# A two-layer hybrid decoder step in float32: a fifth projection chunk in seven products, the softmax scale in TensorE's turn, and three smaller moves

## The chip, the core and the metric

The kernel runs on one core of a Trainium2 chip. The metric is the device time of one execution in microseconds (us). All arithmetic is float32. The core has five engines with instruction queues of their own, and semaphores order them: TensorE (PE in the profile, its weight loads PEld), VectorE (DVE), ScalarE (ACT), GpSimd (POOL) and SyncE (SP), which issues most DMAs.

## What is computed

Two decoder layers over 512 prompt tokens and 8 sampled tokens (520 columns). Each layer projects its input into heads for a sparse attention and for a retention, mixes them, and runs a feed-forward of width 4096.

```python
D_MODEL, SEQ, DEPTH, DEC_BATCH, PAST_LEN = 1024, 512, 2, 8, 256
HEAD_DIM, H_A, H_B, H_IDX, D_IDX, TOPK_MAX, D_FF = 64, 8, 8, 4, 64, 256, 4096
COL_SIZES = (W_A, W_A, W_A, H_IDX * D_IDX, D_IDX, H_IDX, W_B, W_B, W_B, W_B)
...
def trunk_layer(x, l, pos, mixer_a, s0, ...):
    h = rmsnorm(x, g_mix_pre[l])
    qa, ka, va, qi, ki, wi, qb, kb, vb, gb = project_mixers(h, w_in[l], pos)   # h @ w_in, then rope
    a = mixer_a(qa, ka, va, qi, ki, wi)
    b, S = retention_mixer(qb, kb, vb, gb, s0, g_ret[l])
    m = jnp.concatenate([a.reshape(B, T, W_A), b], axis=-1) @ w_out[l]
    x = x + rmsnorm(m, g_mix_post[l])
    f = jnp.square(jax.nn.relu(rmsnorm(x, g_ffn_pre[l]) @ w_up[l])) @ w_down[l]
    return x + rmsnorm(f, g_ffn_post[l]), ka, va, ki, S
...
def dsa_prompt(qa, ka, va, qi, ki, wi):        # per block of 128 queries
    sc = indexer_scores(qi_blk, ki, wi_blk)     # causal, -inf above the diagonal
    _, sel = lax.top_k(sc, topk)                # topk = 128 of 512 keys
    return sparse_attend(q_blk, gather_rows(ka, sel), gather_rows(va, sel), valid)

def sparse_attend(q, kg, vg, valid):
    s = einsum(q, kg) * HEAD_DIM ** -0.5
    p = jax.nn.softmax(where(valid, s, -inf), axis=-1)
    return einsum(p, vg)
```

## The kernel before, in words

**Projection.** `w_in` is worked in eight chunks, `c` = 0 to 7: the indexer's q, k and head weights (324 columns), then chunks of 512 columns: q of the attention (1), k (2), v (3), then q, k, gate and v of the retention (4, 5, 6, 7). The 512 prompt tokens are four tiles of 128, the 8 sampled tokens a fifth (`NT` = 4, `TILES` = 5). `project` (L817) does a chunk tile by tile: 8 contraction steps of 128x512 for each token tile (L838). `project_blocks` (L859) does the chunks listed in `BLOCKED` in another way: weights and input are cut into 2x2 blocks, and seven block products (numbers 1 to 7, in the order `BLOCKS` = 1, 0, 2, 6, 5, 7, 3, 4, where 0 is the sampled tokens) take the place of eight. A block product is 8 matmuls of 128x256 (L893). It needs sums of weight blocks (four per chunk, `weight_sum` on VectorE or `chunk_sum` on GpSimd), sums of input blocks (`first_sum_of`, `input_sum`), and sums of the products (`chunk_u2`, `chunk_u3`, `chunk_c22`, `chunk_c12`, `chunk_c21` on VectorE; `take_p1`, `take_p5`, `take_first`, `scale_quad` on ScalarE). Two PSUM banks take turns; a product waits until the bank's former content was read. In the kernel before, chunks 1, 4, 5 and 6 are done so; chunk 2 is done by tiles, and its tiles go through ScalarE's `evacuate` into a buffer `raw`, from which `rope` on VectorE makes the rotated keys.

**Work between the matmuls.** `project` and `project_blocks` call a function after each contraction step; it puts other TensorE work there by hand, as (part, step) pairs: `beside_k` for chunk 2, `beside_v` for chunk 3, and so on. A wait that isn't met there holds all of TensorE's queue.

**Selection.** `select_top` (L1920) finds the 128 highest scores of a query in 16 rounds of MAX8 and MATCH_REPLACE8 for blocks 1, 2, 3 (256, 384, 512 keys), and the sampled tokens' 64 in 8 rounds. Rounds are put between other VectorE work by hand; six of block 3's are kept for the attention (`late_rounds`).

**Attention of the prompt.** 32 pairs of query block and head are worked in 36 steps, between the matmuls of the end of chunk 4 and of chunks 5 and 6 (`ATT_BLOCKS`, `head_steps`). For a pair `j` in block `b`, TensorE makes the scores at step `j` or just before (L1038), VectorE masks them and finds the maximum (`masked_max`, L1939), ScalarE takes the exponential and its row sum (L1509), VectorE inverts the row sum (L1953) and multiplies the probabilities by it (L1956), TensorE transposes the b+1 blocks of 128x128 at step `j+3` (L1048), ScalarE copies them from PSUM (L1504), and TensorE multiplies by the values two steps later (L1025). Each engine goes through the steps in program order.

**Between the layers.** Layer 0's last outputs are squared on ScalarE (`square`, L1335) and added on GpSimd (`add_square`, L2503) into one row of partial sums, which `token_sums` (L784) reduces over the partitions on TensorE, by matmuls with one moving column, beside the first chunk of layer 1. The square roots (L1351, L1356) and VectorE's `token_scales` follow, and the chunk's tiles are scaled by them as they leave PSUM (`evacuate(0, ..)`).

## Time and profile before

| | before |
|---|---|
| median of 3 runs | 1544.49 us (1543.09 to 1544.61) |
| the profiled execution | 1544.89 us, its span 1543.1 us |
| busy share of the span: TensorE / weight loads / VectorE / ScalarE / GpSimd | 99% / 77% / 55% / 30% / 31% |
| chain that ended last | TensorE 89%, VectorE 7%, ScalarE 2% |

The span runs from the first to the last instruction; 1.8 us lie around it. A matmul's end is modelled in the trace, so that rows of one engine can overlap: how long a group took TensorE is read from its start to the start of the next. A row's bracket says how long the engine was idle before it, and who released it.

### The profile page before, as it was taken

How to read it: one execution, taken by the hardware profiler on the slowest of the kernel's cores; microseconds unless marked ns; L12 is line 12 of the kernel's file. 1: busy time of each engine (PE TensorE's matmuls, PEld its weight loads, DVE VectorE, ACT ScalarE, POOL GpSimd, SP SyncE). 2: the span in 40 equal slices, each digit the busy share in tenths (PEclk: the TensorE clock that was granted, in tenths of full speed). 3: DMA queues.
4: the chain of work that ended last, by engine and by line, in shares of the span. 5: the costliest groups of instructions: out<-in, count | busy, mean ns of one | idle time of the engine just before them, and what ended most of it. 6: DMA issues, size and time to landing. Idle time of an engine off the chain costs nothing.

```text
span 1543.1 us, 22165 instructions
## 1 busy us (share of the span) xinstructions
PE 1526.8 (99%) x8150; PEld 1187.7 (77%) x8150; DVE 853.2 (55%) x1724; ACT 461.5 (30%) x1069; POOL 484.9 (31%) x418
## 2 busy tenths in 40 slices
PE   8999999999999999999999999999999999999998
PEld 6556766688888888888865467667888888888887
DVE  6797896846652013332588979958466510133335
ACT  5322466125321003310253125551352300132101
POOL 0004301024653424344320052010347433244361
PEclk9999999999999999999999999999999999999999
DMA  6417311024332122212233272112143322322211
GB/s 210 157 55 246 110 56 55 8 81 140 134 111 104 58 110 82 83 59 105 66 104 109 86 243 83 56 57 80 35 140 133 109 82 78 114 82 82 83 55 56
DMA packets 52812, 150.42 MB, mean 97 GB/s; under 512 B 8250, under 2 KB 29506, under 8 KB 39394
## 3 DMA queue, kind: packets, MB, share of 16 engines
q1 hardware_dynamic: 45778, 140.52, 26.5%
q10 hardware_dynamic: 6928, 8.50, 1.6%
q8 instruction: 65, 1.06, 0.3%
q14 instruction: 41, 0.34, 0.1%
HBM read 139.79 MB, written 9.02 MB: 96 GB/s over the span
## 4 chain that ended last, share of the span: by engine, by line
PE 89%; DVE 7%; ACT 2%; issue 1%; DMA 0%; POOL 0%; SPq 0%; DVEq 0%; ACTq 0%; POOLq 0%
PE ps L1240 47%; PE ps L893 13%; PE ps L838 10%; PE ps L1178 7%; PE ps L1048 2%; PE ps L1038 2%; PE ps L813 1%; DVE x_feat L2074 1%; PE ps L1025 1%; PE ps L800 1%; DVE s_sb L2072 1%; DVE arena L2151 1%; PE ps L906 1%; PE ps L950 1%; DVE s_sb L2070 1%
## 5 line engine op out<-in xcount | busy, mean ns | idle before, releaser
L1240 PE MATMUL ps<-arena,wring 128*128 128x256 f32 (+1 forms) x1280 | 285.8, 382 | 0.3 <-DVE arena L2158 0.3
L1240 PEld LDWEIGHTS ps<-arena,wring 128*128 128x128 f32 x1280 | 243.0, 190 | 37.7 <-DVE arena L2158 1.1
L838 PE MATMUL ps<-wring,h_feat 128*128 128x512 f32 (+1 forms) x432 | 190.5, 580 | 0.0
L2520 POOL TENSOR_TENSOR wring<-wring,arena 128x512 f32<-128x512 f32 (+1 forms) x48 | 78.7, 1640 | 344.5 <-PE ps L1240 321.2
L1240 PE MATMUL ps<-h_feat,wring 128*128 128x256 f32 (+1 forms) x768 | 176.8, 382 | 1.0 <-DVE arena L2158 1.0
L1240 PEld LDWEIGHTS ps<-h_feat,wring 128*128 128x128 f32 x768 | 145.8, 190 | 23.3 <-DVE arena L2158 1.8
L838 PEld LDWEIGHTS ps<-wring,h_feat 128*128 128x128 f32 x432 | 77.9, 190 | 72.6 <-issue 68.1
L1240 PE MATMUL ps<-mix,wring 128*128 128x256 f32 (+1 forms) x512 | 120.1, 382 | 0.0
L1240 PE MATMUL ps<-arena 128*128 128x264 f32 x512 | 119.2, 386 | 0.0
L1178 PE MATMUL ps<-mix,wring 128*128 128x256 f32 (+1 forms) x512 | 115.0, 383 | 0.0
L2503 POOL TENSOR_TENSOR pt_sb<-pt_sb 128x256 f32<-128x256 f32 (+1 forms) x94 | 74.5, 792 | 121.3 <-ACT pt_sb L1335 118.4
L1240 PEld LDWEIGHTS ps<-arena 128*128 128x128 f32 x512 | 97.3, 190 | 16.4
L1240 PEld LDWEIGHTS ps<-mix,wring 128*128 128x128 f32 x512 | 97.3, 190 | 15.2
L1178 PEld LDWEIGHTS ps<-mix,wring 128*128 128x128 f32 x512 | 96.5, 190 | 14.6
L893 PE MATMUL ps<-wring,h_feat 128*128 128x256 f32 x384 | 95.7, 386 | 0.7 <-ACT arena L1416 0.7
L1571 ACT ACTIVATE arena<-arena 128x264 f32<-128x264 f32 (+1 forms) x96 | 40.4, 421 | 182.7 <-DVE arena L2158 134.5
L2520 POOL TENSOR_TENSOR arena<-wring 128x512 f32<-128x512 f32 (+1 forms) x48 | 79.4, 1654 | 36.8 <-DMA wring<-in_w_all 28.4
L1399 ACT ACTIVATE arena<-ps,rtok 8x128 f32<-8x128 f32 (+3 forms) x96 | 43.4, 452 | 129.5 <-PE ps L838 120.3
L893 PEld LDWEIGHTS ps<-wring,h_feat 128*128 128x128 f32 x384 | 69.1, 191 | 15.2 <-issue 6.1
L2520 POOL TENSOR_TENSOR wring<-wring 128x512 f32<-128x512 f32 (+1 forms) x48 | 79.4, 1654 | 3.8
L2520 POOL TENSOR_TENSOR arena<-arena,wring 128x512 f32<-128x512 f32 (+1 forms) x48 | 79.2, 1649 | 3.8
L2574 POOL COPY arena<-kTs 128x4 f32<-128x4 f32 x16 | 3.1, 191 | 217.4 <-ACT kTs L1637 202.7
(260 smaller groups left out, 2234.4 us busy)
## 6 DMA issues: line engine op xcount, KB each, us to landing
wring<-in_w_all SPq DMA_DIRECT2D x108, 1024.0 KB, 5.1
arena<-in_cache_k SPq DMA_DIRECT2D x32, 256.0 KB, 5.2
arena<-in_cache_v SPq DMA_DIRECT2D x32, 256.0 KB, 4.1
o_k_out<-arena ACTq DMA_DIRECT2D x2, 1024.0 KB
o_v_out<-arena ACTq DMA_DIRECT2D x2, 1024.0 KB
arena<-in_state SPq DMA_DIRECT2D x2, 1024.0 KB, 4.8
o_rets_out<-arena ACTq DMA_DIRECT2D x2, 1024.0 KB, 10.7
wring<-in_w_idx SPq DMA_DIRECT2D x3, 648.0 KB, 4.0
```

Source lines behind the costliest of these rows:

```text
L800: last = mm(ps[:, bank_of(0, t), 0:W_IDX], h_feat[:, k, token_cols(t)], wt, start=(k == 0), stop=(k == KD - 1))
L813: last = mm(ps[32 * g:32 * g + NB, bank_of(c, i), 0:c1 - c0], h_feat[:, k, SEQ:TOK], wt[:, (k % 4) * width + c0:(k % 4) * width + c1], sta ...
L838: last = mm(ps[:, bank_of(c, i), 0:width], h_feat[:, k, token_cols(t)], wt, start=(k == 0), stop=(k == KD - 1))
L893: last = mm(product_bank(c, n)[:, t, :], b, a, start=(opens(n) and k == 0), stop=(j == 3), skip_group_check=True)
L1038: mm(ps[:, 4 + e, 0:(b + 1) * P], qT[rr, h // 2, b * P:(b + 1) * P], kT[rr, h // 2, 0:(b + 1) * P], start=True, stop=True).then_inc(att_mm, 1)
L1048: last = nc.tensor.transpose(ps[:, 2 + j % 2, m * P:(m + 1) * P], p_sb[j % P_SLOTS][:, m * P:(m + 1) * P], idn[:])
L1178: last = mm(ps[:, item_bank(n), 0:span(h)], wring[u % SLOTS][:, (m % 2 * KD + k) * P:(m % 2 * KD + k + 1) * P], mix[:, k, HALVES[h]], star ...
L1240: last = mm(out, a[:, j, :], b, start=(opens(n) and j == 0), stop=(j == nk - 1), skip_group_check=True)
L1399: nc.scalar.activation(dst[:, c0:c1], ps[rr, bank_of(c, i), 0:c1 - c0], ACT.Copy, scale=rtok[rr, sc, t:t + 1]).then_inc(done, 1)
L1571: nc.scalar.activation(f, f, ACT.Relu).then_inc(act_step, 1)
L2503: nc.gpsimd.tensor_tensor(ssum[:, hc], ssum[:, hc], sqr[added % 2][:, 0:span(h)], ALU.add).then_inc(sq_used, 1)
L2520: nc.gpsimd.tensor_tensor(dst, in0, in1, op).then_inc(s_ready, 1)
```

## The change

1. Chunk 2 joins `BLOCKED` and goes through `project_blocks`. Its weight sums are made on GpSimd, at the layer's start of that queue; its input sums are those made for chunk 1. The transposes of q, the sampled tokens' scores and the transposes of the sampled k move to other places of chunk 2; VectorE's and ScalarE's orders are rewritten around it.
2. In the attention VectorE no longer multiplies the probabilities. It inverts the row sum; ScalarE multiplies the identity by it, row by row, into a 128x128 diagonal (`diag_inv`), two steps after the exponential; and TensorE multiplies each block of unscaled probabilities with the diagonal, where it transposed the scaled ones.
3. Three selection rounds of block 3 move from before and just after the sampled tokens' softmax to behind `own_values(0)`.
4. The squares of the last two feature tiles of the second half go from ScalarE straight to TensorE's `token_sums` in the layer that follows, and not through GpSimd's additions.
5. At a layer's start, ScalarE takes the first product of chunk 1 ahead of the sampled tokens of chunk 0, and VectorE makes the second half's token scales ahead of `rope(0, 1)`.

The core of the diff:

```diff
@@ -51,7 +51,7 @@
 CHUNKS = 8
 CONSTS = 10
 FT = 16
-BLOCKED = (1, 4, 5, 6)
+BLOCKED = (1, 2, 4, 5, 6)
 BLOCKS = (1, 0, 2, 6, 5, 7, 3, 4)
 ATT_STEPS = NT * NH + 4
...
@@ -262,7 +262,7 @@
 
 
 def square_direct(norm, h, k):
-    return (norm, h) == (4, 1) and k in (4, 6)
+    return k in {(4, 1): (4, 6), (5, 1): (KD - 2, KD - 1)}.get((norm, h), ())
...
@@ -552,7 +553,9 @@
 
             return ps[:, [n for n in range(8) if n != stat_bank(4)][k], 0:span(1)]
 
-        def direct_square(k):
+        def direct_square(norm, k):
+            if norm == 5:
+                return sqr[(k + 1) % 2][:, 0:span(1)]
             return p1_at(LAST - 3 + (k == 6))
 
...
@@ -586,10 +589,10 @@
 
         def tokens_of(c):
 
-            return {1: zr[1], 4: zr[1], 5: zr[0], 6: gate}[c]
+            return {1: zr[1], 2: zr[0], 4: zr[1], 5: zr[0], 6: gate}[c]
 
         def sums_of_chunk(c):
-            return first_cs if c == 1 else cs
+            return {1: first_cs, 2: [first_cs[1], cs[1]]}.get(c, cs)
...
                 up(stat_mm)
 
             def token_sums(h):
 
-                for t in ((0, 1), (2, 3))[h]:
-                    last = mm(ps[:, 6 + h, t:t + 1], ssum[:, token_cols(t)], ones[:, 0:1], start=True, stop=True)
+                terms = [ssum[:, HALVES[h]]]
+                if now[0] and h:
+                    for k in (KD - 2, KD - 1):
+                        pe.wait_ge(sq_ready, past(sq_ready) - PER_LAYER["sq_ready"] + square_number(now[0] - 1, 5, 1, k)[0])
+                        terms.append(direct_square(5, k))
+                ends = len(terms) - 1
+                for e, t in enumerate(((0, 1), (2, 3))[h]):
+                    for n, a in enumerate(terms):
+                        last = mm(ps[:, 6 + h, t:t + 1], a[:, e * P:(e + 1) * P], ones[:, 0:1], start=(n == 0), stop=(n == ends))
                 for q4 in range(0, P if h else 0, 32):
-                    last = mm(ps[q4:q4 + NB, 6 + h, NT:TILES], ssum[:, SEQ:TOK], ones[:, 0:1], start=True, stop=True)
+                    for n, a in enumerate(terms):
+                        last = mm(ps[q4:q4 + NB, 6 + h, NT:TILES], a[:, 2 * P:2 * P + NB], ones[:, 0:1], start=(n == 0), stop=(n == ends))
...
@@ -961,32 +972,34 @@
                     last.then_inc(sdot_mm, 1)
 
             def beside_k(i, k):
-                if (i, k) == (0, 3):
+                if (i, k) == (0, 5):
                     pe.wait_ge(wx_ready, past(wx_ready) + 1)
                     for g in range(2):
                         last = nc.tensor.transpose(ps[:, 6, 64 + g * NB:64 + (g + 1) * NB], wx[:, g, :], idn[0:NB, 0:NB])
                     last.then_inc(wm_mm, 1)
-                if (i, k) == (0, KD - 1):
+                if (i, k) == (2, 1):
                     pe.wait_ge(wm_ready, past(wm_ready) + 1)
                     pe.wait_ge(srelu_done, past(srelu_done) + 1)
                     for g in range(2):
                         last = mm(ps[0:NB, 6, P:P + L], wm[:, g, :], rs[:, g, :], start=(g == 0), stop=(g == 1))
                     last.then_inc(ssc_mm, 1)
-                if (i, k) == (1, KD - 1):
+                if (i, k) == (4, 3):
                     pe.wait_ge(rope_done, past(rope_done) + 2 * TILES)
                     pe.wait_ge(dot_read, past(dot_read) + 3 * NI)
                     transpose_group(zr[1], *pairs[0])
                     transpose_group(zr[1], *pairs[1])
-                if (i, k) in ((2, 1), (2, 3)):
-                    transpose_group(zr[1], *pairs[2 + k // 2])
+                if (i, k) in ((5, 1), (5, 5)):
+                    transpose_group(zr[1], *pairs[2 + k // 4])
+                if (i, k) == (5, 3):
+                    pe.wait_ge(rope_done, past(rope_done) + 2 * TILES + 1)
+                    pe.wait_ge(ts_read, past(ts_read) + 2)
+                    transpose_sample(zr[0], pairs)
 
             def beside_v(i, k):
                 if (i, k) == (2, 1):
                     pe.wait_ge(rope_done, past(rope_done) + 3 * TILES)
-                    pe.wait_ge(ts_read, past(ts_read) + 2)
                     transpose_group(zr[0], *pairs[0])
                     transpose_group(zr[0], *pairs[1])
-                    transpose_sample(zr[0], pairs)
                 if (i, k) in ((2, 3), (2, 5)):
...
@@ -1039,13 +1052,13 @@
                            start=True, stop=True).then_inc(att_mm, 1)
                 if 3 <= i < NT * NH + 3:
                     j = i - 3
-                    pe.wait_ge(p_ready, past(p_ready) + j + 1)
+                    pe.wait_ge(diag_ready, past(diag_ready) + j + 1)
                     if j >= 2:
                         pe.wait_ge(pt_ready, past(pt_ready) + j - 1)
                     else:
                         pe.wait_ge(om_ready, past(om_ready) + 2)
                     for m in range(j // NH + 1):
-                        last = nc.tensor.transpose(ps[:, 2 + j % 2, m * P:(m + 1) * P], p_sb[j % P_SLOTS][:, m * P:(m + 1) * P], idn[:])
+                        last = mm(ps[:, 2 + j % 2, m * P:(m + 1) * P], p_sb[j % P_SLOTS][:, m * P:(m + 1) * P], diag_inv[j % 2][:], start=True, stop=True)
...
@@ -1246,7 +1259,7 @@
                     first_chunk()
                 project(0, beside_idx)
                 project_blocks(1, beside_q)
-                project(2, beside_k)
...
@@ -1410,6 +1424,10 @@
 
             def take_p1(c):
 
+                if c == 2:
+                    act.wait_ge(out_ki, past(out_ki) + 32)
+                    act.wait_ge(tr_mm, past(tr_mm) + 3)
+                    act.wait_ge(ts_mm, past(ts_mm) + 1)
...
@@ -1510,6 +1528,11 @@
                                          bias=neg_mx[:, i % 2:i % 2 + 1], scale=-1.0,
                                          accum_out=rsum[:, i % P_SLOTS:i % P_SLOTS + 1]).then_inc(p_exp, 1)
                     act.wait_ge(p_exp, up(p_exp))
+                if 2 <= i < NT * NH + 2:
+                    j = i - 2
+                    act.wait_ge(rinv_ready, past(rinv_ready) + j + 1)
+                    nc.scalar.activation(diag_inv[j % 2][:], idn[:], ACT.Copy, scale=rinv[:, j % P_SLOTS:j % P_SLOTS + 1]).then_inc(diag_ready, 1)
+                    act.wait_ge(diag_ready, up(diag_ready))
...
@@ -1586,9 +1609,10 @@
                     token_roots(1)
                     for i in range(2):
                         evacuate(0, i)
-                for i in range(2, TILES):
-                    evacuate(0, i)
+                evacuate(0, 2)
+                evacuate(0, 3)
                 take_p1(1)
+                evacuate(0, NT)
                 evacuate(1, 1)
...
@@ -1622,21 +1646,25 @@
                 nc.scalar.activation(rs[:], ps[:, 2:4, 0:L], ACT.Relu).then_inc(srelu_done, 1)
                 act.wait_ge(srelu_done, up(srelu_done))
                 scale_quad(1, "21", proj_c21)
+                take_p1(2)
                 act.wait_ge(wm_mm, past(wm_mm) + 1)
                 nc.scalar.activation(wm[:], ps[:, 6, 64:64 + 2 * NB].rearrange("p (g b) -> p g b", g=2), ACT.Copy).then_inc(wm_ready, 1)
                 act.wait_ge(wm_ready, up(wm_ready))
-                evacuate(2, 0)
                 evacuate(2, 1)
-                take_groups([qT[:, h, :] for h in range(4)])
-                for i in range(2, TILES):
-                    evacuate(2, i)
-                evacuate(3, 0)
-                evacuate(3, 1)
-                take_groups([kT[:, 0, :], kT[:, 1, :]])
+                take_first(2)
+                take_groups([qT[:, h, :] for h in range(2)])
+                take_p5(2)
+                take_groups([qT[:, 2, :]])
                 act.wait_ge(ts_mm, past(ts_mm) + 3)
                 nc.scalar.activation(kTs[:], ps[:, 7, 0:4 * NB].rearrange("p (h b) -> p h b", b=NB), ACT.Copy).then_inc(ts_read, 1)
                 act.wait_ge(ts_read, up(ts_read))
-                take_groups([kT[:, 2, :], kT[:, 3, :]])
+                take_groups([qT[:, 3, :]])
+                scale_quad(2, "22", proj_c22)
+                scale_quad(2, "12", proj_c12)
+                scale_quad(2, "21", proj_c21)
+                evacuate(3, 0)
+                evacuate(3, 1)
+                take_groups([kT[:, h, :] for h in range(4)])
...
@@ -1948,13 +1976,11 @@
                     masked_max(i + 1)
                 if 1 <= i <= NT * NH:
                     j = i - 1
-                    n, c = (j // NH + 1) * P, j % 2
                     dve.wait_ge(p_exp, past(p_exp) + j + 1)
-                    v.reciprocal(rinv[:, c:c + 1], rsum[:, j % P_SLOTS:j % P_SLOTS + 1]).then_inc(dve_step, 1)
-                    dve.wait_ge(dve_step, up(dve_step))
-                    p = p_sb[j % P_SLOTS][:, 0:n]
-                    v.tensor_scalar(p, p, rinv[:, c:c + 1], None, ALU.mult).then_inc(p_ready, 1)
-                    dve.wait_ge(p_ready, up(p_ready))
+                    if j >= P_SLOTS:
+                        dve.wait_ge(diag_ready, past(diag_ready) + j - P_SLOTS + 1)
+                    v.reciprocal(rinv[:, j % P_SLOTS:j % P_SLOTS + 1], rsum[:, j % P_SLOTS:j % P_SLOTS + 1]).then_inc(rinv_ready, 1)
+                    dve.wait_ge(rinv_ready, up(rinv_ready))
...
@@ -2283,9 +2309,9 @@
                     token_scales(1)
                     dve.wait_ge(tabs_in, 32)
                 rope(0, 0)
-                rope(0, 1)
                 if l:
                     token_scales(1)
+                rope(0, 1)
...
@@ -2326,28 +2352,32 @@
                 rope(1, 3)
                 rope(1, 0)
                 rope(1, 1)
-                select_top(sc[1], top8[:], 4)
-                dve.wait_ge(out_ki, past(out_ki) + 32)
-                dve.wait_ge(tr_mm, past(tr_mm) + 3)
-                dve.wait_ge(ts_mm, past(ts_mm) + 1)
-                rope(2, 0)
-                select_top(sc[1], top8[:], TOPK_P // 8 - 6)
-                block_mask(1)
-                rope(2, 1)
+                rope(2, NT)
                 dve.wait_ge(ssc_mm, past(ssc_mm) + 1)
                 v.tensor_copy(works[:], ps[0:NB, 6, P:P + L]).then_inc(ssc_read, 1)
                 dve.wait_ge(ssc_read, up(ssc_read))
-                select_top(works[:], tops[:], TOPK_S // 8)
+                select_top(works[:], tops[:], 2)
+                chunk_u2(2)
+                select_top(works[:], tops[:], TOPK_S // 8 - 2)
                 v.tensor_scalar(bias_s[:], works[:], MARK, NEG, ALU.not_equal, ALU.mult).then_inc(sbias_ready, 1)
                 dve.wait_ge(sbias_ready, up(sbias_ready))
+                select_top(sc[1], top8[:], 1)
+                chunk_u3(2)
+                chunk_c22(2)
+                select_top(sc[1], top8[:], 3)
+                chunk_c12(2)
+                select_top(sc[1], top8[:], 1)
                 rope(2, 2)
-                select_top(sc[2], top8[:], 1)
                 rope(2, 3)
-                select_top(sc[2], top8[:], 1)
-                rope(2, 4)
-                select_top(sc[2], top8[:], TOPK_P // 8 - 2)
+                chunk_c21(2)
+                select_top(sc[1], top8[:], 1)
+                rope(2, 0)
+                rope(2, 1)
+                select_top(sc[1], top8[:], TOPK_P // 8 - 8)
+                block_mask(1)
+                select_top(sc[2], top8[:], TOPK_P // 8)
                 block_mask(2)
-                select_top(sc[3], top8[:], 3)
+                select_top(sc[3], top8[:], 1)
...
@@ -2355,7 +2385,7 @@
                     dve.wait_ge(dve_step, up(dve_step))
                     v.tensor_scalar(nms[:, g:g + 1], mxs[:, g:g + 1], -ATT_SCALE, None, ALU.mult).then_inc(smx_ready, 1)
                     dve.wait_ge(smx_ready, up(smx_ready))
-                select_top(sc[3], top8[:], 2)
+                select_top(sc[3], top8[:], 1)
                 for g in range(2):
                     dve.wait_ge(sp_exp, past(sp_exp) + g + 1)
                     v.reciprocal(ris[:, g:g + 1], sms[:, g:g + 1]).then_inc(dve_step, 1)
@@ -2364,8 +2394,9 @@
                     dve.wait_ge(sp_ready, up(sp_ready))
                 select_top(sc[3], top8[:], 4)
                 chunk_u2(4)
-                select_top(sc[3], top8[:], TOPK_P // 8 - 9 - len(late_rounds))
+                select_top(sc[3], top8[:], 1)
                 own_values(0)
+                select_top(sc[3], top8[:], TOPK_P // 8 - 7 - len(late_rounds))
...
@@ -2566,6 +2600,8 @@
 
             for l in range(DEPTH):
                 now[0] = l
+                for n in range(1, 5):
+                    chunk_sum(2, n)
                 pool.wait_ge(ts_read, past(ts_read) + 3)
```

The rest of it are semaphore counts, the same cases extended to chunk 2 (`first_in1` and `first_in4` as its input sums, the index of its weight sums), and the removal of its way through `raw`.

## Rows read from the trace of the kernel before

**Rows 1.** The page: busy us of each engine, TensorE's granted clock in slices.

```profile
PE 1526.8 (99%) x8150; PEld 1187.7 (77%) x8150; DVE 853.2 (55%) x1724; ACT 461.5 (30%) x1069; POOL 484.9 (31%) x418
...
PEclk9999999999999999999999999999999999999999
```

**Rows 2.** TensorE's waits, the longest of ten: us, times, longest.

```profile
PE ps L800 <- ACT h_feat L1307: 4.8, 1, 4.8
```

**Rows 3.** TensorE's groups by shape: count, busy us, mean ns, idle before.

```profile
L838 PE MATMUL ps<-wring,h_feat 128*128 128x512 f32 x384 | 175.7, 598 | 0.0
...
L906 PE MATMUL ps<-idn,arena 128*128 128x128 f32 x144 | 21.3, 277 | 0.7 <-ACT arena L1491 0.5 <-DVE arena L1871 0.2
...
L1048 PE MATMUL ps<-idn,p_more 128*128 128x128 f32 x80 | 15.6, 293 | 0.0
...
L1120 PE MATMUL ps<-arena 128*128 128x128 f32 x64 | 8.4, 275 | 0.0
```

**Rows 4.** The chain that ended last: start us, us, line, instructions merged.

```profile
83.41 10.30 PE ps L838 x24
...
143.13 4.75 PE ps L893 x22
```

**Rows 5.** Timeline of TensorE: start us, us; four transposes, eight product instructions.

```profile
233.28 0.66 PE L1048 MATMUL ps<-idn,p_sb 128*128 128x128 f32 x4
...
297.24 1.05 PE L1120 MATMUL ps<-arena 128*128 128x128 f32 x8
```

**Rows 6.** First layer's attention: stretch, length, busy us of PE, PEld, DVE, ACT.

```profile
166.80:262.00 95.20, 95.20 (x748) 68.61 (x746) 79.69 (x195) 56.65 (x136) 11.87 (x14) 1.00 0.17 65
```

**Rows 7.** VectorE's scalings by shape, two of eight groups, columns as Rows 3.

```profile
L1956 DVE TENSOR_SCALAR p_more<-p_more,rinv 128x512 f32<-128x512 f32 x8 | 3.9, 487 | 0.3
...
L1956 DVE TENSOR_SCALAR p_sb<-p_sb,rinv 128x128 f32<-128x128 f32 x8 | 2.9, 356 | 0.3
```

**Rows 8.** Timelines of three engines at the first steps of the attention, first layer.

```profile
166.25 0.69 DVE L1896 TENSOR_TENSOR arena<-ps,arena 128x512 f32<-128x512 f32 x1
...
166.87 0.27 PE L1048 MATMUL ps<-idn,p_sb 128*128 128x128 f32 x1
...
167.37 0.40 ACT L1509 ACTIVATE p_more<-s_sb,neg_mx 128x128 f32<-128x128 f32 x1 [3.92 <-DVE neg_mx L1939]
167.67 0.19 ACT L1509 ACTIVATION_READ_ACCUMULATOR p_more<-s_sb,neg_mx 128x1 f32 x1
...
168.97 0.28 ACT L1504 ACTIVATE pt_sb<-ps 128x128 f32<-128x128 f32 x1
```

**Rows 9.** Timeline: one GpSimd weight sum, a VectorE addition beside another.

```profile
140.51 3.16 POOL L2556 TENSOR_TENSOR wring<-wring 128x256 f32<-128x256 f32 x4 [5.36 <-PE ps L813]
...
157.67 1.18 DVE L1890 TENSOR_TENSOR arena<-arena 128x512 f32<-128x512 f32 x1
```

**Rows 10.** Timelines of VectorE and TensorE before the first layer's attention.

```profile
134.74 0.42 DVE L2354 TENSOR_REDUCE mxs<-ps 128x1 f32<-128x257 f32 x1 [2.25 <-PE ps L1008]
...
139.92 0.36 DVE L2363 TENSOR_SCALAR p1s<-p1s,ris 128x257 f32<-128x257 f32 x1
...
142.53 0.60 PE L1070 MATMUL ps<-idn,p1s 128*128 128x128 f32 x4
...
156.94 0.69 DVE L1884 TENSOR_TENSOR arena<-ps,arena 128x512 f32<-128x512 f32 x1 [5.21 <-PE ps L893]
```

**Rows 11.** Timelines of GpSimd and TensorE between the layers.

```profile
784.60 3.31 POOL L2503 TENSOR_TENSOR pt_sb<-pt_sb 128x264 f32<-128x264 f32 x2 [0.46 <-ACT pt_sb L1335]
...
787.96 0.61 PE L787 MATMUL ps<-ones,pt_sb 128*128 128x1 f32 x4 [2.05 <-POOL pt_sb L2503]
788.49 0.21 PE L789 MATMUL ps<-ones,pt_sb 128*8 128x1 f32 x8
...
796.12 1.99 PE L893 MATMUL ps<-wring,h_feat 128*128 128x256 f32 x8 [0.71 <-ACT arena L1416]
...
798.27 1.09 PE L906 MATMUL ps<-idn,arena 128*128 128x128 f32 x8 [0.15 <-DVE arena L1871]
```

54 lines of the change are left out of this document (30 added, 24 removed).

## The prediction

> **What bounds the kernel now.** I read the page first, then TensorE's waits, then its groups by shape and the chain of waits, and last the timelines around each edit. The page shows TensorE busy for 1526.8 of 1543.1 us with its full clock, level 9 (2.4 GHz), in every slice [rows 1]. Busy alone proves little, because ends are modelled; the waits settle it: the longest of the ten lines is 4.8 us, at the very start of the program [rows 2], and the transposes of the attention show 0.0 us of idle time before them [rows 3]. So TensorE runs densely, and an instruction added to its queue or taken from it moves the end by what it takes there, while work of another engine counts only where TensorE would have to wait for it. The price list therefore is TensorE's. One thing must be seen in the groups: 384 rows of 128x512 belong to chunks 2, 3 and 7 in two layers, which have 3 x 2 x 32 = 192 matmuls. A matmul is two rows. A transpose is one: L906 does 18 groups of four full-width transposes in each of two layers, 144, and has 144 rows [rows 3].
>
> **Chunk 2 in seven products.** It removes 4 tiles x 8 steps = 32 matmuls, 64 rows of 512 columns. The chain has 24 of them in 10.30 us, 0.429 each [rows 4]: 27.5 us. It adds 7 x 8 = 56 matmuls, 112 rows of 256 columns; 22 such rows took 4.75 us, 0.216 each [rows 4]: 24.2 us. The sampled tokens' part, the q transposes and the score product are moved within TensorE's queue and not changed in number. Gain 3.3 us per layer, 6.6 us in all.
>
> What hides the rest: a weight sum takes GpSimd 3.16 us [rows 9], four take 12.6. The first two may start when the fourth part of chunk 1 is done and are wanted at the fourth part of chunk 2; between lie seven parts, six of them products of 16 rows x 0.216 = 3.5 us, so about 21 us for 6.3 us of work. The third and fourth have three products, 10.4 us, for 3.2 and at most 6.3 us. They cost nothing on GpSimd, where nothing else is queued before the sampled keys. VectorE is the tight cover. It gets five additions of 0.69 us each [rows 10], 3.5 us, and TensorE reaches the next place where it needs VectorE's softmax 3.3 us earlier; an addition beside a GpSimd sum took 1.18 us [rows 9] against 0.69 for a like one [rows 8], so the two late sums may cost another 2 to 4 us. To pay 9 to 11 us it has 2.25 us of waiting at 134.74 us, 2.25 us from the end of its scaling (139.92 + 0.36) to TensorE's row at 142.53 [rows 10], and what the three moved selection rounds leave: two passes over 512 elements each, at 0.69 a pass 4.1 us. That is 8.6 us: nearly even. I take a wait of 0.3 us per layer and keep 0 to 2. Sum -6.0 us, bounds -6.6 to -2.6.
>
> **The three rounds** go to where VectorE idles for 5.21 us before the last sums of chunk 4 [rows 10]; 4.1 us fit, at no cost. If they didn't, the additions behind them would hold TensorE's bank by 1 us at most, inside the bounds above.
>
> **The diagonal.** A layer has 8 heads x (1+2+3+4) = 80 blocks to turn. Each was one row; as a product with a float32 matrix it is two, of the same 128 columns. Four transposes have 0.66 us in the timeline, and eight rows of full 128-column products 1.05 [rows 5]: doubling four costs 0.39, 0.0975 a block. That is the lower bound; the upper is 1.05/8 = 0.131. I take half of a 256-column row, 0.108 [rows 4], since the columns streamed set both. 160 blocks x 0.108 = 17.3 us more on TensorE, bounds 15.6 to 21. There is no idle time there to swallow it [rows 3].
>
> The timeline thus puts a turned block at one row, and a product at two. The Trainium skill, Perfetto Trace Analysis, section Transposes, asks for transposes to be done as transposes and not as standard matmuls, as they skip the arithmetic; it speaks against this edit. It gives no figure; the sum by it has the sign of mine, and the number stays that of the rows.
>
> What it frees: VectorE's scalings, 0.36 to 0.49 us each by shape [rows 7], 64 of them, some 27 us. VectorE is busy for 79.69 of 95.20 us of the first layer's attention [rows 6], but TensorE doesn't wait there, so the 27 us buy nothing directly. What it adds elsewhere: ScalarE makes 64 diagonals; the nearest rows are its copy of 128x128 from PSUM at 0.28 and its exponential of 128x128 at 0.40 [rows 8], so 18 to 26 us on an engine that is busy 30% of the span [rows 1]. Scaling the identity row by row costs no other engine anything.
>
> **The new wait.** TensorE's product for pair j, at step j+3, now waits for a diagonal that stands in ScalarE's queue behind the exponential of pair j+2, which waits for VectorE's maximum of that pair. Before, the scaled block was ready a step earlier. Behind the waiting product stand all the projection's matmuls. At the first step it shows: TensorE turned the first block at 166.87, but the exponential of pair 2 started at 167.37 and its row sum was read until 167.86 [rows 8]. With 0.34 us for the diagonal and 0.36 us of relief on VectorE [rows 7] TensorE would go on near 167.9: 1.0 us lost. With each step VectorE saves another 0.36 to 0.49 us and TensorE comes 0.11 to 0.43 us later, so the gap closes; I take 1.4 us per layer, 2.8 us, and keep 0 to 8.
>
> **Squares and the layer's start.** Between the layers TensorE waited 2.05 us for GpSimd's last additions, 0.71 us for ScalarE's copy of product 1 and 0.15 us for a rope [rows 11]. The additions' two last terms are gone (3.31 us on GpSimd for two), so the 2.05 go, and ScalarE's new order removes the 0.71: -2.9 us. The sums get three terms for one: eight more rows like the four that took 0.53 to the next row, and sixteen like the eight of 0.21 [rows 11], 1.06 + 0.42 at most; I take 1.2. In exchange the sampled tokens of chunk 0 come behind the copy of product 1, and their rope gates the transposes in both layers: the 0.15 us wait is what is late next. Its cover was only that long, so I take 0.5 us in each layer. Sum -0.7, bounds -2.9 to +1.5.
>
> **Sum.** -6.0 + 17.3 + 2.8 - 0.7 = +13.4 us, on the profiled execution's 1544.9: 1558.3. The median of the runs is 0.4 lower, so **1558**. About 0.2%, 3.1 us, is what a measurement of this kernel can tell from no change; this is four times that.
>
> **Rivals.** (a) *Turning by a product costs TensorE no more than the transpose did*, because the moving operand is the same 128 columns. Then the 17.3 us fall away and the time is 1541: faster, by 0.2%. It decides from 13.4/160 = 0.08 us a block downward. Against it: every product of the trace has two rows, that of 128 columns too [rows 3]. 7%. (b) *The order of ScalarE's queue paces the attention.* After a score product come two maxima, an exponential with its read, a diagonal, about 2.3 us with seams, before TensorE's next product but one. If VectorE is in a rope when the scores land, TensorE waits. For it: VectorE had 80 of 95 us. Against it: the scalings leave. At 0.4 us for each of 16 pairs of steps in two layers it is 13 us in place of 2.8: 1568. 12%. (c) *VectorE can't follow chunk 2*: the additions and the contention come on top and TensorE waits for the sampled softmax until the gain is gone: 1564. 7%. (d) My forecast, 1558: 74%.
>
> **How the numbers follow.** The forecast's bounds together reach from 1544.5 - 6.6 + 15.6 + 0 - 2.9 = 1551 to 1544.5 - 2.6 + 21 + 8 + 1.5 = 1572; not all ends come at once, and (b) and (c) lie at 1568 and 1564. I give 1551 to 1569, which leaves out (a) and the far end of (b). Faster by over 0.2% is most of (a), 0.05; within 0.2% is its rest and a sum of good ends, 0.03; slower 0.92.
>
> **What would show it.** After: 160 diagonal products as 320 rows, near 0.108 us from start to start; 112 more rows at 0.216 in place of 64 at 0.43; no scaling rows on VectorE, and its busy time in the attention down by some 13 us a layer; a wait of about 1 us on ScalarE before the first diagonal product; no wait for GpSimd between the layers. The attention should be 8 to 10 us longer, chunk 2 about 3 us shorter. I am wrong if the turning rows stay at 160, if the attention grows by much more than its rows, or if TensorE waits for VectorE in or behind chunk 2.

## The result and the profile after

The changed kernel took 1566.91 us in the median of four runs (1565.87 to 1567.68), the kernel before 1544.55 (1543.09 to 1545.50); the ratio is 1.0143, with a 95% interval of 1.0130 to 1.0155. It is 22.4 us slower. The forecast was 1558 with a range of 1551 to 1569: the sign and the range held, the sum was 9 us short.

| | before | after |
|---|---|---|
| median of the runs, us | 1544.55 | 1566.91 |
| span of the profiled execution, us | 1543.1 | 1564.7 |
| TensorE busy, us (rows) | 1526.8 (8150) | 1543.8 (8430) |
| VectorE busy, us | 853.2 | 847.4 |
| ScalarE busy, us | 461.5 | 492.6 |
| GpSimd busy, us | 484.9 | 510.8 |

From here on the spans are compared, 1564.7 - 1543.1 = 21.6 us. The busy time of TensorE grew by 17.0 only, so the waits have to be read beside it. First the page and TensorE's waits of after, which answer to [rows 1, 2] (line, releaser: us in total, times, longest):

```profile
PE 1543.8 (99%) x8430; PEld 1227.3 (78%) x8430; DVE 847.4 (54%) x1670; ACT 492.6 (31%) x1145; POOL 510.8 (33%) x448
...
PE ps L811 <- ACT h_feat L1320: 4.8, 1, 4.8
PE ps L1061 <- ACT diag_inv L1534: 3.7, 6, 1.0
PE ps L1083 <- ACT arena L1683: 3.1, 2, 1.6
PE ps L917 <- DVE arena L1899: 1.0, 2, 0.5
```

Two long waits are new, each in both layers: for the diagonals (L1061), and at the transposes of the sampled tokens' probabilities (L1083, which were L1070). The wait for a rope (L917) is now in both layers, 1.0 us where it was 0.15, and a short one, 0.25 in each layer, stands ahead of chunk 3 (L849, below). TensorE's clock is at level 9, 2.4 GHz, in every slice, as before. TensorE's groups by shape (count, busy us, mean ns of one, idle before) answer to [rows 3]:

```profile
L849 PE MATMUL ps<-wring,h_feat 128*128 128x512 f32 x256 | 118.1, 598 | 0.5 <-DVE arena L1924 0.5
...
L1061 PE MATMUL ps<-diag_inv,p_sb 128*128 128x128 f32 x160 | 26.3, 295 | 4.0 <-ACT diag_inv L1534 3.7
L1061 PE MATMUL ps<-diag_inv,p_more 128*128 128x128 f32 x160 | 26.1, 294 | 0.0
```

The 512-column rows fell from 384 to 256, chunk 2's two times 64; the turning rows rose from 160 to 320. So the change does what it says. Where the time went is read from the start of one landmark on TensorE to the start of the next, in both timelines. The first fence is of before, the second of after, and each line is the first row of a stretch: chunk 2, the sampled transposes, the retention, then the same in the second layer.

```profile
62.75 3.60 PE L838 MATMUL ps<-wring,h_feat 128*128 128x512 f32 x8
...
307.60 3.70 PE L1178 MATMUL ps<-mix,wring 128*128 128x256 f32 x16
...
827.08 3.60 PE L838 MATMUL ps<-wring,h_feat 128*128 128x512 f32 x8
...
906.86 0.60 PE L1070 MATMUL ps<-idn,p1s 128*128 128x128 f32 x4
...
1071.12 3.70 PE L1178 MATMUL ps<-mix,wring 128*128 128x256 f32 x16
```

```profile
63.20 2.75 PE L904 MATMUL ps<-wring,h_feat 128*128 128x256 f32 x12
...
142.08 0.63 PE L1083 MATMUL ps<-idn,p1s 128*128 128x128 f32 x4 [1.62 <-ACT arena L1683]
...
319.42 3.70 PE L1191 MATMUL ps<-mix,wring 128*128 128x256 f32 x16
...
836.54 2.75 PE L904 MATMUL ps<-wring,h_feat 128*128 128x256 f32 x12
...
915.25 0.63 PE L1083 MATMUL ps<-idn,p1s 128*128 128x128 f32 x4 [1.46 <-ACT arena L1683]
...
1092.73 2.62 PE L1191 MATMUL ps<-mix,wring 128*128 128x256 f32 x11
```

| stretch on TensorE | first layer, us | second layer, us |
|---|---|---|
| up to chunk 2 (in the second layer from the retention before it) | 62.75 to 63.20: +0.45 | 519.48 to 517.12: -2.36 |
| chunks 2 and 3, up to the sampled transposes | 79.78 to 78.88: -0.90 | 79.78 to 78.71: -1.07 |
| from there to the retention (the attention) | 165.07 to 177.34: +12.27 | 164.26 to 177.48: +13.22 |

The six sum to 21.61, the whole difference of the spans; behind the second attention nothing changes. The +0.45 is the least firm: with the new start of the layer chunk 2 begins at 63.2 to 64.2 us in the six traces that have it, with the old one at 62.5 to 62.75 in three. The row of the first layer's sampled transposes before stands at 142.53 [rows 10]. So three things are to be explained: the attention costs 25.5 us, chunk 2 gives 2.0 where 6.0 were forecast, and the layers' starts give 1.9.

In the attention the price can be read group by group (a group is the turned blocks of one pair). From the start of a turning group to the start of the next row, mean of the eight groups of the first layer: one block 0.182 before and 0.338 after, two 0.276 and 0.550, three 0.409 and 0.794, four 0.481 and 0.981. Each further block costs about 0.100 as a transpose and 0.214 as a product. The sum over the 80 blocks is 8 x (0.156 + 0.274 + 0.385 + 0.500) = 10.5 us, 0.131 a block. Two pieces of the timeline of after show it, a group of four blocks, and the first step with its wait:

```profile
241.27 1.16 PE L1061 MATMUL ps<-diag_inv,p_sb 128*128 128x128 f32 x8
242.26 1.03 PE L904 MATMUL ps<-arena 128*128 128x256 f32 x4
...
167.62 0.49 PE L1061 MATMUL ps<-diag_inv,p_sb 128*128 128x128 f32 x2 [1.01 <-ACT diag_inv L1534]
167.94 1.46 PE L904 MATMUL ps<-wring,h_feat 128*128 128x256 f32 x6
```

The group of eight rows takes 0.99 us to the next row; the four transposes of [rows 5] took 0.49, with the next row at 233.77. The named waits for a diagonal are 1.01, 0.55 and 0.29 in each layer, 1.85. A bracket counts from the modelled end of the row ahead; read from start to start, the rows ahead of these three waits are 1.17, 0.62 and 0.45 us longer than their like, and the one ahead of the second group, too short for a bracket, 0.21 (169.34 to 169.97): 2.45 in each layer, 4.9. VectorE, as forecast, is relieved, from 79.69 us of the stretch [rows 6] to 67.39, and TensorE has nothing from it. This is the same stretch after (length, busy of PE, PEld, DVE, ACT, POOL):

```profile
166.50:274.60 108.10, 106.11 (x827) 79.26 (x827) 67.39 (x163) 69.67 (x168) 12.45 (x14) 1.00 0.15 58
```

### The profile page after: what moved, and what is told of

Read it like the earlier page. It is cut to its first block, busy times and chain, and to the rows that moved or that the text cites. A ratio compares the mean times of both kernels' runs of the same rounds, so it can differ in the third digit from the quotient of the medians.

```text
span 1564.7 us, 22876 instructions
## 1 busy us (share of the span) xinstructions
PE 1543.8 (99%) x8430; PEld 1227.3 (78%) x8430; DVE 847.4 (54%) x1670; ACT 492.6 (31%) x1145; POOL 510.8 (33%) x448
## 4 chain that ended last, share of the span: by engine, by line
PE 78%; DVE 16%; ACT 4%; issue 2%; DMA 0%; ACTq 0%; SPq 0%; POOL 0%; DVEq 0%; POOLq 0%
PE ps L1253 47%; PE ps L904 9%; PE ps L1191 7%; PE ps L849 3%; PE ps L1061 3%; DVE arena L1953 2%; DVE top L1951 2%; PE ps L1051 1%; PE ps L1038 1%; PE ps L811 1%; DVE arena L1897 1%; DVE arena L1899 1%; DVE rstd_ffn L1895 1%; DVE rstd_ffn L1893 1%; DVE x_feat L2100 1%
## 5 line engine op out<-in xcount | busy, mean ns | idle before, releaser
L1253 PEld LDWEIGHTS ps<-h_feat,wring 128*128 128x128 f32 x768 | 145.8, 190 | 22.4 <-DVE arena L2184 0.8
L849 PE MATMUL ps<-wring,h_feat 128*128 128x512 f32 (+1 forms) x304 | 132.9, 572 | 0.5 <-DVE arena L1924 0.5
L904 PE MATMUL ps<-wring,h_feat 128*128 128x256 f32 x480 | 118.5, 386 | 0.0
L904 PEld LDWEIGHTS ps<-wring,h_feat 128*128 128x128 f32 x480 | 86.4, 190 | 17.5 <-issue 7.1
L849 PEld LDWEIGHTS ps<-wring,h_feat 128*128 128x128 f32 x304 | 54.4, 190 | 47.5 <-issue 42.6
L1571 ACT ACTIVATE p1s<-ps 128x256 f32<-128x256 f32 x40 | 15.4, 384 | 162.3 <-PE ps L1253 162.2
L2625 POOL TENSOR_TENSOR arena<-arena,gret 128x512 f32<-128x512 f32 (+1 forms) x10 | 12.9, 1287 | 164.0 <-ACT arena L1422 159.1
## 6 DMA issues: line engine op xcount, KB each, us to landing
o_rets_out<-arena ACTq DMA_DIRECT2D x2, 1024.0 KB, 10.5
```

The costliest lines, as they stand in the source:

```text
L849: last = mm(ps[:, bank_of(c, i), 0:width], h_feat[:, k, token_cols(t)], wt, start=(k == 0), stop=(k == KD - 1))
L904: last = mm(product_bank(c, n)[:, t, :], b, a, start=(opens(n) and k == 0), stop=(j == 3), skip_group_check=True)
L1253: last = mm(out, a[:, j, :], b, start=(opens(n) and j == 0), stop=(j == nk - 1), skip_group_check=True)
```

## The experiments

**Is it the rows?** The first run keeps everything of the changed kernel but the second row of each turned block; it leaves out the scaling by the reciprocal, which the product did.

```diff
-last = mm(ps[:, 2 + j % 2, ...], p_sb[...][:, ...], diag_inv[j % 2][:], start=True, stop=True)
+last = nc.tensor.transpose(ps[:, 2 + j % 2, ...], p_sb[...][:, ...], idn[:])
```

> The changed kernel with one edit: TensorE turns the blocks by the old transposes of one row. The diagonals are still made and still waited for, so every queue but TensorE's is as in the changed kernel; what is left out is the scaling by the reciprocal. Theory A (the second row of each product is what the attention pays for): in the two traces the 80 blocks of a layer take 10.5 us more from start to start as products, 0.131 each, so 160 rows fewer give back about 21 us: 1566.9 - 21 = 1546; as TensorE then comes earlier to each diagonal, up to 3 us of that may return as waits: 1545 to 1549. Theory B (the order of ScalarE's queue paces the attention, the rows fill time that would be waited anyway): the waits for the diagonal grow by most of what the rows give back: 1558 to 1566.

It took 1547.81 us against 1544.93 for the kernel before on the same chip: 1.0018 (1.0009 to 1.0027). Of the 22.4 us, 19.5 are gone with 160 rows. Theory A holds; in theory B the waits should have taken most of it back. They took a little. TensorE's waits and the groups of this run:

```profile
PE ps L1061 <- ACT diag_inv L1534: 4.6, 8, 1.0
...
L1061 PE MATMUL ps<-idn,p_sb 128*128 128x128 f32 x80 | 15.7, 295 | 4.6 <-ACT diag_inv L1534 4.6
```

The wait for the diagonals grows from 3.7 to 4.6 us when TensorE comes sooner, and no more: ScalarE's order costs single waits and doesn't pace the attention. By the traces the two attentions are 19.7 us shorter than in after (177.34 and 177.48 fall to 167.49 and 167.68), and the rows 21.1; the longer waits are the difference.

**The diagonal undone, and the diagonal alone.** The second run takes the whole edit back in the changed kernel; a later one puts it alone into the kernel before.

```diff
-pe.wait_ge(diag_ready, past(diag_ready) + j + 1)
+pe.wait_ge(p_ready, past(p_ready) + j + 1)
...
-nc.scalar.activation(diag_inv[j % 2][:], idn[:], ACT.Copy, scale=rinv[...])
...
+v.tensor_scalar(p, p, rinv[:, c:c + 1], None, ALU.mult).then_inc(p_ready, 1)
```

> The changed kernel with the whole diagonal undone: VectorE scales the probabilities again, TensorE transposes, ScalarE makes no diagonals; chunk 2 in seven products, the moved rounds and the squares stay. Theory A: the attention of the two layers is 12.3 + 13.2 = 25.5 us longer in the changed kernel, all by the diagonal (21 of rows, 3.7 of waits), so the time is 1566.9 - 25.5 = 1541.4, about 3 us under the kernel before: 1540 to 1543. Theory C (the three moved rounds need the VectorE time that the diagonal freed): with 27 us of scalings back VectorE falls behind in the attention and TensorE waits there, 1544 to 1550.

> The kernel before with one part of the change: the diagonal. Chunk 2, the selection rounds and the squares stay as before. Theory A (the diagonal's price is its own: 160 more rows, 10.5 us in each layer, and waits of 1.85 us behind ScalarE's queue): 1544.9 + 24.7 = 1569.6, 1568.5 to 1571. Theory F (part of the attention's growth comes from chunk 2's sums and the moved rounds, which load VectorE and GpSimd beside it): 1562 to 1567.

Without the diagonal the rest of the change took 1542.35 us, ratio 0.9982 (0.9973 to 0.9991), 2.6 us faster than before. The diagonal alone took 1570.29 against 1544.52, ratio 1.0165 (1.0149 to 1.0180), 25.8 us. The two differences add up to 23.2, the change as a whole is 22.4: within the 2 us or so that these intervals leave, the parts don't disturb each other, and theories C and F fall. TensorE's waits of the diagonal alone show the 3.6 us at its own line and the old wait between the layers untouched:

```profile
PE ps L1049 <- ACT diag_inv L1517: 3.6, 6, 1.0
PE ps L788 <- POOL pt_sb L2507: 2.0, 1, 2.0
```

**The waits for the diagonal alone.**

```diff
 def attend(i):                       # ScalarE
+    if 2 <= i < NT * NH + 2:  ... diag_inv of pair i - 2
     if i < NT * NH:           ... exponential of pair i
-    if 2 <= i < NT * NH + 2:  ... diag_inv of pair i - 2
```

> The changed kernel with the diagonal of pair j made before the exponential of pair j+2 in ScalarE's queue, and not behind it; nothing else. Theory A: only the named waits for the diagonal go, 1.01 + 0.55 + 0.29 us in each layer, 3.7 us: 1563.2, 1562 to 1565. Theory B (this order paces the whole attention): much of the 25 us that the attention grew goes with it: 1550 to 1559. Theory D (the diagonal now holds up the exponential, and the scores behind it): nothing or worse, 1566 to 1572.

It took 1562.85 us, ratio 1.0113 (1.0098 to 1.0129); its span is 1561.2, 3.5 under that of after. Theory A holds. ScalarE's timeline shows the first diagonal at 164.69, 2.4 us ahead of the first turned block; a wait of 0.45 at the second step is what stays, so the named sum goes from 3.7 to 0.9. The two attentions are shorter by more than these 2.8 us, by 4.1 (177.34 and 177.48 fall to 175.29 and 175.45), nearer to what the reading from start to start gives:

```profile
164.69 0.40 ACT L1527 ACTIVATE diag_inv<-idn,rinv 128x128 f32<-128x128 f32 x1 [1.03 <-DVE rinv L1982]
167.26 0.40 ACT L1532 ACTIVATE p_more<-s_sb,neg_mx 128x128 f32<-128x128 f32 x1 [2.17 <-DVE neg_mx L1967]
...
167.07 0.38 PE L1061 MATMUL ps<-diag_inv,p_sb 128*128 128x128 f32 x2
```

The exponential stands at 167.26 because its maximum came then; making the diagonal first held up nothing, so theory D falls.

**Why chunk 2 gives so little.** TensorE reaches the sampled part of chunk 3 2.2 us earlier than before, 125.93 against 128.16, and 2.7 counted from chunk 2's start; then it waits 1.62 us for the sampled transposes. VectorE's second maximum of that softmax starts at 137.12 us instead of 134.74 [rows 10], the first at 136.47 instead of 131.87, now without a wait before either: between chunk 2's start and the second maximum VectorE is busy 69.17 us and not 65.51. The chain that ended last, which runs through TensorE here in before [rows 4], goes through VectorE from the start of chunk 2 to these maxima, but for four copies on ScalarE. Two of its longest pieces there (start, us), and where it is long on TensorE again:

```profile
69.72 1.11 DVE arena L1899
...
77.30 1.11 DVE arena L1899
...
142.71 4.75 PE ps L904 x22
```

The fourth run lets the maxima pass one selection round, a mask and another round.

```diff
-select_top(sc[2], top8[:], TOPK_P // 8); block_mask(2); select_top(sc[3], top8[:], 1)
+select_top(sc[2], top8[:], TOPK_P // 8 - 1)
 ... the two maxima of the sampled softmax
-select_top(sc[3], top8[:], 1)
+select_top(sc[2], top8[:], 1); block_mask(2); select_top(sc[3], top8[:], 2)
```

> The changed kernel with one selection round of tile 2, its mask and one round of tile 3 (about 3 us) moved from before to behind the two maxima of the sampled softmax in VectorE's queue; no instruction more or less. Theory A: VectorE comes about 4 us late to these maxima since it has chunk 2's additions, and the transposes of the sampled probabilities, for which TensorE waits 1.62 and 1.46 us, hang on them: 1566.9 - 3 = 1564, 1563 to 1565. Theory E (VectorE is out of time over the whole of chunks 2 to 4, so the lateness only moves to its additions of chunk 4, or ScalarE's two transfer issues between the exponentials and its copy hold the transposes anyway): 1566 to 1568.

It took 1565.69 us, ratio 1.0131 (1.0116 to 1.0147). By time it can't be told from after; the traces tell. The wait at the transposes fell from 3.1 to 0.7 us in the two layers, theory A's mechanism. But the span is only 1.0 shorter. Chunk 2 began 0.4 us later than in after (63.62 against 63.20), where the two programs are the same; and the first layer's lead of 0.8 us is gone in the feed-forward part, which is theory E, at another place than it named. This is where: GpSimd, VectorE and TensorE at one step of the feed-forward part, in the timelines of this run, and below it of after.

```profile
441.67 1.27 POOL L2550 TENSOR_TENSOR arena<-wring 128x512 f32<-128x512 f32 x1 [0.29 <-POOL wring L2550]
...
441.70 1.51 DVE L2137 TENSOR_TENSOR arena<-arena 128x256 f32<-128x256 f32 x1
...
444.20 2.05 PE L1253 MATMUL ps<-h_feat,wring 128*128 128x264 f32 x8 [0.50 <-DVE arena L2184]
```

```profile
442.54 0.43 DVE L2137 TENSOR_TENSOR arena<-arena 128x256 f32<-128x256 f32 x1
...
442.55 1.54 POOL L2551 TENSOR_TENSOR arena<-wring 128x512 f32<-128x512 f32 x1 [0.34 <-POOL wring L2551]
...
444.37 1.94 PE L1253 MATMUL ps<-h_feat,wring 128*128 128x264 f32 x8
```

The same addition of 256 columns takes 1.51 us where GpSimd's sum has started 0.03 us before it, and 0.43 where it starts 0.01 us before GpSimd's, whose sum then takes 1.54 instead of 1.27. TensorE waits 0.50 in the one and not in the other, and goes on at 444.20 and 444.37, nearly the same time. The kernel before has the wait too, 0.48 at 433.19. The traces of before and after have 128 additions of this shape: all 19 that took over 0.6 us started while a GpSimd sum ran, and none of the other 109 did. The Trainium skill, SBUF — State Buffer, section Who interferes with whom, calls this an exclusive lock on the ports that VectorE and GpSimd share; these four rows agree.

**Is there a price for each piece between chunk 2's products?** Chunk 2's 112 rows took 0.2255 us each, (30.39 from 63.20 to the end of the last product at 93.59, less 5.13 for the pieces between) / 112, where the steady product has 0.2155 (16 rows in 3.45). Each of the pieces seemed to cost 0.1 us, so 7 more were made:

```diff
-if (i, k) == (4, 3): transpose_group(pairs[0]); transpose_group(pairs[1])
-if (i, k) in ((5, 1), (5, 5)): transpose_group(pairs[2 + k // 4])
+if (4, 3) <= (i, k) <= (5, 5): one or two of the 16 transposes
```

> The changed kernel without the diagonal (as the run that undid it), with the 16 q transposes that stand in chunk 2 in pieces of 8, 4 and 4 cut into 11 pieces of one or two behind successive products; the same instructions on every engine. Theory S (each time TensorE turns from the 256-column products to another kind of work it loses about 0.1 us, which is why chunk 2's rows took 0.2255 each and not 0.2155): 7 pieces more cost 0.7 us of product rows in each layer, and as much again at most in the transposes, which are then alone or in pairs: chunk 2 takes 0.7 to 1.4 us more in each layer, from the start of its first product to the start of chunk 3; time 1542.35 + 1.4 to 2.8. Rival (the rows of chunk 2 are slower for another reason, such as their operands): chunk 2 within 0.2 us of that run's.

It took 1542.12 us, ratio 0.9984 (0.9974 to 0.9993), as without the finer pieces (0.9982). From chunk 2's first row to chunk 3's it took 30.64 us, and 30.63 in the run without the diagonal, with a wait of 0.17 and of 0.25 in them. Theory S falls: a full-width transpose between two products costs its own 0.11 us and nothing else. TensorE's timeline of this run:

```profile
79.43 0.60 PE L903 MATMUL ps<-arena,mix 128*128 128x256 f32 x2
79.86 0.27 PE L996 MATMUL ps<-idn,arena 128*128 128x128 f32 x1
79.97 0.60 PE L903 MATMUL ps<-arena,mix 128*128 128x256 f32 x2
...
84.74 0.41 PE L923 MATMUL ps<-idn,arena 8*128 8x8 f32 x4
85.08 0.70 PE L903 MATMUL ps<-wring,mix 128*128 128x256 f32 x2
85.62 0.38 PE L996 MATMUL ps<-idn,arena 128*128 128x128 f32 x2
```

Two rows take 0.43 us between full-width transposes (79.43 to 79.86), and 0.54 behind the transposes of 8 rows (85.08 to 85.62). So the 0.1 us belongs to the narrow pieces. The trace of after shows it at each of the four in chunk 2 (the transposes at 65.89 and 83.91, the sampled tokens at 67.16, the score product at 70.09): the product row ahead of a piece takes 0.31 us to the next start and the row behind it 0.32, where a steady one takes 0.2155. That is 0.8 of the 1.1 us by which the 112 rows were slow. It is no price of the change: between the 512-column rows of before such pieces cost as much, 0.52 ahead and 0.53 behind for 0.43, and the sampled k's, which are in chunk 2 only since the change, stood in chunk 3.

**The squares alone.**

```diff
-return (norm, h) == (4, 1) and k in (4, 6)
+return k in {(4, 1): (4, 6), (5, 1): (KD - 2, KD - 1)}.get((norm, h), ())
```

> The kernel before with one part of the change: the last two squares of the second half go into the token sums as terms of their own, and not through GpSimd's additions. ScalarE's and VectorE's order at the layer's start stays as before. Theory A: between the layers the wait of 2.05 us for GpSimd goes, 16 more rows on TensorE take 1.0 us, and the wait of 0.71 us for ScalarE's copy of product 1 stays: 1 us less, 1543.9. Rival: ScalarE's chain behind the sums paces the layer's start, the wait for product 1 grows by what is gained: 1544.9, no difference. A time will hardly tell the two apart, the trace will: start of the second layer's first product against the end of the feed-forward part.

It took 1544.15 us against 1544.52, ratio 0.9998 (0.9989 to 1.0007), which tells nothing; its span is 1542.0, 1.1 under that of before. It has 24 more rows (8174), not the 16 that were expected. In its waits GpSimd is no longer there, and the wait for the copy of product 1 is 1.0 us where it was 0.71 [rows 11]:

```profile
PE ps L903 <- ACT arena L1428: 1.0, 1, 1.0
```

So theory A holds, with 0.3 us for the rival. In the changed kernel this wait is gone as well, since ScalarE takes product 1 first there.

**A version that beats both.** The changed kernel without the diagonal, and with three changes of order.

```diff
 the diagonal undone, the maxima first, as above; the reciprocals behind one round of tile 3, not two
-select_top(sc[1], top8[:], 3); chunk_c12(2); select_top(sc[1], top8[:], 1)
+select_top(sc[1], top8[:], 2); chunk_c12(2); select_top(sc[1], top8[:], 2)
+if l == 0: evacuate(0, NT)           # ScalarE, ahead of take_p1(1)
```

> A version that might beat both kernels: the changed kernel without the diagonal (VectorE scales, TensorE transposes), with the maxima of the sampled softmax before the last selection round of tile 2 and its reciprocals one round earlier, one round of tile 1 moved behind chunk 2's sum 12, and in the first layer the sampled tokens of chunk 0 copied ahead of product 1. Theory A (each of the waits left in chunks 0 to 3 is one of order on VectorE or ScalarE): without the diagonal alone it was 1542.35; 1.5 us in each layer at the sampled transposes, 0.25 in each at chunk 3's bank and 0.5 in the first layer go, 4 us: 1538.4, 1537 to 1540. Theory E (VectorE is out of time there; the waits turn up at its later additions, or a lead is lost again in the feed-forward part, where a wait of 0.5 us for VectorE came back when the softmax was first): 1540.5 to 1542.5.

It took 1538.05 us (1537.79 to 1539.28) against 1544.52, ratio 0.9962 (0.9948 to 0.9975), and so 6.5 us less than the kernel before. Theory A gave 1538.4. TensorE reaches the sampled transposes without a wait, at 139.47 and not at 142.53 as before [rows 10]:

```profile
137.21 2.43 PE L903 MATMUL ps<-wring,h_feat 128*128 128x256 f32 x10
139.47 0.60 PE L1082 MATMUL ps<-idn,p1s 128*128 128x128 f32 x4
...
164.43 1.53 PE L903 MATMUL ps<-wring,h_feat 128*128 128x256 f32 x6 [0.34 <-DVE arena L1921]
```

The waits for chunk 3's bank, and that for the rope in the first layer, are gone from its list too. Theory E has a small part: the last line is a wait of 0.34 us, in the first layer, for a later addition on VectorE (`chunk_c12`), at a place where no other trace has one.

## Why the prediction was right, and where its sum was short

| term | forecast, us | by the traces, us |
|---|---|---|
| 160 blocks as products | +17.3 | +21.1 |
| waits for the diagonal, from start to start | +2.8 | +4.9 |
| chunk 2 and the moved rounds | -6.0 | -2.0 |
| squares and the layers' starts | -0.7 | -1.9 |
| not named | 0 | -0.5 |
| sum | +13.4 | +21.6 |

Two terms missed, both to the same side: the rows by 3.8 us, to the upper end of their bounds, and chunk 2 by 4.0, to outside its own (-6.6 to -2.6). That the time still fell inside the range is owed to its width, which kept 8 us for waits and reached to the rivals' 1568: in part luck.

*What bounds the kernel.* Right. TensorE's queue sets the end: of the 21.1 us of added rows 19.5 came out, and the 12.3 us that VectorE saved in the first attention came out as nothing.

*The diagonal's rows.* The mechanism was right, one row becomes two with nothing to swallow it, and the first run shows it. The size was off: 0.131 us a block. The step that failed is the price, half of a 256-column row from long runs of products: it is the price of the rows alone, and a group costs more where it stands. A further block costs 0.114 more, near the 0.108, but the first of a group 0.156. The timelines show why. The first pair of lines is of before, from the eight rows of [rows 5] to the next row; the second of after, the one group of four blocks in the layer that stands between two product rows:

```profile
297.24 1.05 PE L1120 MATMUL ps<-arena 128*128 128x128 f32 x8
298.13 0.59 PE L838 MATMUL ps<-wring,h_feat 128*128 128x512 f32 x1
...
266.01 1.05 PE L1061 MATMUL ps<-diag_inv,p_more 128*128 128x128 f32 x8
266.90 1.46 PE L904 MATMUL ps<-wring,arena 128*128 128x256 f32 x6
```

Both take 0.89 us. The other 31 groups of a layer stand behind a piece of 64 rows or columns (the scores, the products with the values) or behind a wait, and those of four blocks take 0.99 there, 0.10 more, as at 241.27; a group of four transposes pays only 0.06 for such a place (0.49 against 0.44). So a block costs (0.891 - 0.437) / 4 = 0.1135 more and such a place 0.05, in each layer 80 x 0.1135 + 31 x 0.05 = 10.6 us. That 0.131 is also the upper bound of this step is chance: 1.05 / 8 divides the busy time of a group, whose end is modelled, and from start to start the same group gives 0.111. The Trainium skill, Perfetto Trace Analysis, section Transposes, which the prediction weighed, says not to turn by a standard matmul; here the rule is worth 19.5 us in 160 blocks, by the first run. Rival (a) falls: turning by a product costs 2.1 times as much for each further block.

*The new wait.* 1.0 us was forecast at the first step and 1.01 came, in the way that was forecast; the sum was 3.7 by the brackets and 4.9 from start to start for 2.8, inside the bounds of 0 to 8. The gap did not simply close with the steps: the wait of 0.55 at 182.68 stands behind 2.6 us of ScalarE's other copies (178.73 to 181.35). Rival (b), the queue's order as the pace of the attention, reached about the right time by the wrong way: it wanted 13 us of waits; the list has 3.7, and with the rows gone only 4.6.

*Chunk 2.* The row count was right. Up to the sampled part of chunk 3 the stretch fell from 65.41 to 62.73 us, though it holds a wait of 0.25, which is 0.5 from start to start: the rows gave 3.2 for 3.3. Then the waits of 1.62 and 1.46 us, 1.8 and 1.6 from start to start, took most of it, and what is left is the 0.90 and 1.07 of the table. So rival (c) came to pass in part, and with it the prediction's own sign of being wrong, that TensorE waits for VectorE in or behind chunk 2. The step that failed is the cover of VectorE. It counted 2.25 us of waiting at 134.74 and another 2.25 from the end of VectorE's scaling to TensorE's transposes [rows 10]. The first is real and was used up. The second was no slack: the transposes wait for ScalarE's copies, which stand behind the exponentials and two transfer issues. In the timeline of before the copies end 0.77 us ahead of the transposes:

```profile
140.06 0.42 ACTq L1652 DMA_DIRECT2D o_vs_out<-arena  x1
140.53 1.23 ACT L1655 ACTIVATE arena<-ps 128x512 f32<-128x512 f32 x2 [0.92 <-PE ps L1064]
```

That is 140.53 + 1.23 = 141.76 against 142.53. (The bracket names TensorE; but the issue ahead of the copies ended only at 140.48.) After the change TensorE comes earlier by more than that, and the chain behind the maxima (table load, exponentials, issues, copies) starts as late as before, its table load at 137.16 us in both traces: in before it followed a copy that waited for TensorE, in after it waits for VectorE's maxima; the fourth run, which starts it sooner, takes 2.4 of the 3.1 us away. The wait was forecast at 0.3 us a layer, with a bound of 2; with chunk 3's bank it was 1.9 and 1.7 by the brackets, 2.3 and 2.1 from start to start. The other part of the step, that sums on GpSimd would slow VectorE's additions, held, and is most of what VectorE lost: the sampled tokens' rope, 0.41 us a piece before, took 0.83, and eight pieces of three ropes between 69.72 and 78.40, beside GpSimd's sums for chunk 2, took 3.3 us more in all, of the 3.7 by which VectorE's busy time grew.

*The three rounds.* At no cost, as forecast: no wait stands behind them, and the run without the diagonal, with VectorE's scalings back, has none either. They were not run alone.

*Squares and the layers' starts.* The waits of 2.05 and 0.71 us are gone, and the sampled tokens' rope costs 0.55 and 0.48, as forecast 0.5. The 24 more rows took 1.06 us for 1.2. From start to start the two waits cost 2.21 and 0.78, which gives 2.21 + 0.78 - 0.33 - 1.06 = 1.6 us at the second layer's start, and 2.36 were measured: the stretch holds the feed-forward part as well. From its first row to the first row of the second layer it took 396.57 us in before (369.96 to 766.52) and 395.81 in after (381.78 to 777.59). Of this 0.8 us the wait at 433.19, which after happens not to have, is 0.64 from start to start; so that part of the term is no gain of the squares, and 0.1 stays unexplained. The new order at the layer's start was not run alone.

*Not named.* The first attention of before holds a wait of 0.57 us for VectorE at 292.02, 0.74 from start to start, which after doesn't have. The other 0.2 us of the two attentions stay open.

## What to carry to other kernels

Where TensorE sets the end, relief of another engine is worth nothing until a TensorE row goes with it: count the rows first, price a group from its start to the start of the next and not by its busy time, and look at what stands beside it, since a narrow neighbour cost 0.1 us here. A wait costs more than its bracket says, by the part of the row ahead that the next would have overlapped (0.16 us behind a 256-column row). A slack is read at the waiting instruction, over all the engines that release it; the engine that one has in mind may be done long before the one that counts. And a lead won early can be lost at a collision far behind it, so an edit of order is judged by the trace at its place, beside the time at the end.

## What the runs showed of the hardware

Three numbers were not expected. A full-width float32 transpose between two products costs 0.11 us, whether 8 stand together or one alone, but a narrow piece, such as the transposes of 8 rows, makes the product row ahead of it and the row behind it 0.1 us longer each, and a group of products behind a piece of 64 rows took 0.99 us where it took 0.89 between full-width rows. A VectorE addition of two SBUF operands, 256 columns, takes 0.43 us or 1.51, as it starts 0.01 us before a GpSimd sum or 0.03 us behind its start. And a diagonal of 128x128 made from the identity takes ScalarE 0.40 us, as long as its exponential of the same shape.
